# Order of the first loads, eight value groups ahead of the keys, and a last tile in three parts

## What was changed

- The gain row, tile 0 and the constants go through SyncE's queue; GpSimd's queue gets tiles 1 and 2, both halves of the value weights, tiles 3 to 7, key weights `kA`, then `kvB`. Tile 8 and the later ones go through SyncE's queue, where each is issued after later steps than before.
- Eight value groups, not five, run ahead of the first key group; the turns (`x_turn`), scalings and squares of later tiles are placed anew.
- TensorE multiplies the identity with `hTh` 3, 3 and 4 times after the first three turns; nobody reads the results (`bank(0)`).
- The gain vector is copied in two halves, and ScalarE executes a square of one element first.
- The last tile's down products are in parts of 512, 256 and 256 columns, each with its own addition and store.

```diff
-    LEAD = 5
-    FRONT = {e: e + LEAD for e in range(10)}
-    FRONT.update({11: 15, 13: 16, 15: 17, 17: 18, 19: 19})
+    LEAD = 8
+    WARM = (3, 3, 4)
+    V_AT = {e: e + 6 for e in range(2, 10)}
+    V_AT.update({11: 16, 13: 17, 15: 18, 17: 19})
+    XTURN_AT = {e: e + 7 for e in range(1, 10)}
+    XTURN_AT.update({11: 17, 13: 18, 15: 19})
...
+    LAST = [(6, 0, 512), (7, 512, 256), (4, 768, 256)]
...
 # TensorE
-        x_turn(0)
+        for e in range(3):
+            x_turn(e)
+            if e == 0:
+                PE.wait_ge(s_hT, 1)
+            for i in range(WARM[e]):
+                PE.matmul(bank(0), lhsT=ident[:], rhs=hTh[:, 0:4, 0:128], start=True, stop=True)
         v_group(0)
-        x_turn(1)
-        for e in range(1, LEAD):
-            if e > 1:
+        x_turn(3)
+        v_group(1)
+        v_group(2)
+        for e in range(3, LEAD):
+            if e + 1 < LEAD:
                 x_turn(e + 1)
             v_group(e)
-            if e == 1:
-                x_turn(2)
         for e in range(NE):
-            if e in FRONT:
-                if FRONT[e] + 1 < NE:
-                    x_turn(FRONT[e] + 1)
-                v_group(FRONT[e])
+            if e in XTURN_AT:
+                x_turn(XTURN_AT[e])
+            if e in V_AT:
+                v_group(V_AT[e])
             if e >= 2:
                 turn(e - 2)
             k_group(e)
...
+                if tile == NT - 1:
+                    for piece, (bk, c0, w) in enumerate(LAST):
+                        if piece == 2:
+                            PE.wait_ge(s_fin, tile)
+                        for j in range(NFC):
+                            ins = PE.matmul(bank(bk)[:, 0:w], lhsT=uT[j][:, i * 128:(i + 1) * 128],
+                                            rhs=WD[j][:, c0:c0 + w], start=(j == 0), stop=(j == NFC - 1))
+                        ins.then_inc(s_dmm, 1)
+                    continue
...
 # VectorE
+                if tile == NT - 1:
+                    DVE.wait_ge(s_x2l[tile % 2], 16 * (tile // 2 + 1))
+                    for piece, (bk, c0, w) in enumerate(LAST):
+                        DVE.wait_ge(s_dmm, tile + 1 + piece)
+                        v = x2t[tile % 2][:, c0:c0 + w]
+                        DVE.tensor_tensor(out=v, in0=bank(bk)[:, 0:w], in1=v, op=ALU.add).then_inc(s_fin, 1)
+                    continue
...
 # ScalarE
+        ACT.activation(out=early[:], in_=onesrow[0:1, 0:1], func=AF.Square)
         for e in range(4):
             x_square(e)
         for e in range(LEAD):
             v_copy(e)
-            x_square(e + 4)
+            if e < 4:
+                x_square(e + 4)
+            elif e == 6:
+                x_square(8)
...
 # GpSimd
-        load_x(0)
+        load_x(1)
+        load_x(2)
         load_w("vA", 0, 2)
-        load_x(1)
         load_w("vA", 1, 2)
...
-        for e in range(2, 4):
+        for e in range(3, 5):
             load_x(e)
...
         x_rstd(0)
-        load_x(4)
         load_x(5)
+        load_x(6)
         x_rstd(1)
+        load_x(7)
         load_w("kA")
-        load_x(6)
+        x_rstd(2)
         load_w("kvB")
...
 # SyncE
         def x_load(e):
-            SP.wait_ge(s_hs, e - 4)
+            SP.wait_ge(s_hs, 7 if e < 11 else e - 3)
...
         SP.dma_start(out=grow[:], in_=gmix).then_inc(s_gv, 16)
+        SP.dma_start(out=xt[0][:], in_=xe[0:128, :]).then_inc(s_x0, 16)
         SP.dma_start(out=cst[:], in_=consts).then_inc(s_cst, 16)
-        x_load(7)
         for e in range(LEAD):
             v_store(e)
-            x_load(e + 8)
+            if 5 <= e:
+                x_load(e + 3)
```

More of the change, by code:

```diff
@@ L130, in build_program @@
     qsB = at("qsB", [128, 1], F32, SM + 32)
+    early = at("early", [1, 1], F32, SM + 64)
     sinkexp = at("sinkexp", [128, 8], F32, SM + 96)
@@ L226, in build_program @@
     s_xld = [sem("xld%d" % i) for i in range(8)]
+    s_x0 = sem("x0")
     s_gv, s_cst, s_gbc = sem("gv"), sem("cst"), sem("gbc")
@@ L268, in build_program @@
     KAv = KAT[:].rearrange("p a (k b x c) -> p a k b x c", b=8, x=2, c=16)
-    NXP = 7
+    NXP = 8
     VONES = (0, 1, 5, 6, 18, 19)
@@ L297, in build_program @@
     GATE_AT = {n: [m // 8 for m in GMM_AT[n] if m % 8 == 7] for n in range(NA + NB)}
-    LEAD = 5
-    FRONT = {e: e + LEAD for e in range(10)}
-    FRONT.update({11: 15, 13: 16, 15: 17, 17: 18, 19: 19})
+    LEAD = 8
[4 more added lines that the diff above has]
+    XTURN_AT.update({11: 17, 13: 18, 15: 19})
+    XSCALE_AT = {e: e + 8 for e in range(9)}
+    XSCALE_AT.update({9: 17, 11: 18, 13: 19})
+    XSQ_AT = {0: (9,), 1: (10,), 2: (11,), 3: (12, 13)}
+    XSQ_AT.update({e: (e + 10,) for e in range(4, 10)})
     def gate_bank(g):
@@ L513, in branch @@
             if u == 0:
-                PE.wait_ge(s_xwy[c], 32 if c < NXP else 16)
+                PE.wait_ge(s_xwy[c], 32 if c > 0 else 16)
             if k < 2:
@@ L581, in pe_program @@
         for half in range(2):
-            ins = PE.matmul(bank(half), lhsT=onesrow[:], rhs=grow[:, half * 512:(half + 1) * 512],
-                            start=True, stop=True)
-        ins.then_inc(s_gbc, 1)
-        x_turn(0)
-        v_group(0)
-        x_turn(1)
-        for e in range(1, LEAD):
-            if e > 1:
+            PE.matmul(bank(half), lhsT=onesrow[:], rhs=grow[:, half * 512:(half + 1) * 512],
+                      start=True, stop=True).then_inc(s_gbc, 1)
+        for e in range(3):
[4 more added lines that the diff above has]
+                PE.matmul(bank(0), lhsT=ident[:], rhs=hTh[:, 0:4, 0:128], start=True, stop=True)
+        v_group(0)
+        x_turn(3)
[3 more added lines that the diff above has]
+            if e + 1 < LEAD:
                 x_turn(e + 1)
             v_group(e)
-            if e == 1:
-                x_turn(2)
         for e in range(NE):
-            if e in FRONT:
-                if FRONT[e] + 1 < NE:
-                    x_turn(FRONT[e] + 1)
-                v_group(FRONT[e])
+            if e in XTURN_AT:
+                x_turn(XTURN_AT[e])
+            if e in V_AT:
+                v_group(V_AT[e])
             if e >= 2:
@@ L835, in dve_program @@
         DVE.tensor_copy(out=ident[:], in_=identf[:]).then_inc(s_ident, 1)
-        DVE.wait_ge(s_gbc, 1)
-        DVE.tensor_copy(out=gvec[:], in_=bank(0, 2)).then_inc(s_scale, 1)
+        for half in range(2):
+            DVE.wait_ge(s_gbc, half + 1)
+            ins = DVE.tensor_copy(out=gvec[:, half * 512:(half + 1) * 512], in_=bank(half))
+        ins.then_inc(s_scale, 1)
         h_scale(0)
-        for e in range(LEAD + 1):
+        for e in range(LEAD):
             h_copy(e)
-            h_scale(e + 1)
+            if e + 1 < LEAD:
+                h_scale(e + 1)
         for e in range(NE):
[L843 to L847, removed]
+            if e in XSCALE_AT:
+                h_scale(XSCALE_AT[e])
+            if e in XTURN_AT:
+                h_copy(XTURN_AT[e])
             if e >= 1:
@@ L912, in x_square @@
         def x_square(e):
-            if e < NXP:
+            if e == 0:
+                ACT.wait_ge(s_x0, 16)
+            elif e < NXP:
                 ACT.wait_ge(s_xwy[e], 16)
@@ L1038, in silu @@
             ACT.activation(out=sgb[s][:], in_=bank(2 * s), func=AF.Silu).then_inc(s_silu, 1)
+        ACT.wait_ge(s_scale, 1)
+        ACT.activation(out=early[:], in_=onesrow[0:1, 0:1], func=AF.Square)
         for e in range(4):
@@ L1043, in act_program @@
             v_copy(e)
-            x_square(e + 4)
+            if e < 4:
+                x_square(e + 4)
+            elif e == 6:
+                x_square(8)
         for e in range(NE):
-            if e in FRONT:
-                v_copy(FRONT[e])
+            if e in V_AT:
+                v_copy(V_AT[e])
             if e >= 2:
@@ L1050, in act_program @@
             square(e)
-            if e in FRONT and FRONT[e] + 4 < NE:
-                x_square(FRONT[e] + 4)
+            for x in XSQ_AT.get(e, ()):
+                x_square(x)
             root(e)
@@ L1200, in pool_program @@
         x_rstd(0)
-        load_x(4)
         load_x(5)
+        load_x(6)
         x_rstd(1)
+        load_x(7)
         load_w("kA")
-        load_x(6)
+        x_rstd(2)
         load_w("kvB")
[L1207 to L1212, removed]
-        for e in range(NE):
[L1214 to L1218, removed]
+        for e in range(2):
+            v_ones(e)
+        for e in range(3, 8):
+            x_rstd(e)
+        for e in (5, 6):
+            v_ones(e)
+        x_rstd(8)
+        for e in range(NE):
+            for x in XSQ_AT.get(e, ()):
+                x_rstd(x)
+            if e in V_AT and V_AT[e] in VONES:
+                v_ones(V_AT[e])
             if 2 <= e < 10 and e % 2 == 0:
@@ L1348, in sp_program @@
         SP.dma_start(out=grow[:], in_=gmix).then_inc(s_gv, 16)
+        SP.dma_start(out=xt[0][:], in_=xe[0:128, :]).then_inc(s_x0, 16)
         SP.dma_start(out=cst[:], in_=consts).then_inc(s_cst, 16)
```

(15 more changed lines are left out.)

## The program it belongs to

```python
h = rms_norm(x, norm_mix)
proj = h @ w_in                      # q_a k_a v_a q_b k_b v_b g_a g_b
q_a, k_a = rms_norm(q_a), rms_norm(k_a)      # per head of 64
o_a = neighbourhood_attention(q_a, k_a, v_a, rpb_a)
q_b, k_b = rms_norm(q_b), rms_norm(k_b)
o_b = sliding_window_attention(q_b, k_b, v_b, sink_b, t5_table)
y = sigmoid(g_a) * (o_a @ w_branch_a) + sigmoid(g_b) * (o_b @ w_branch_b)
x = x + y @ w_out
h = rms_norm(x, norm_ffn)
x = x + (silu(h @ w_gate) * (h @ w_up)) @ w_down
```

## The kernel as it stood

| | before |
|---|---|
| time, median of 3 runs | 949.96 us (949.96 to 978.55) |
| profiled execution, its own time | 949.14 us |
| its span, slowest core (core 3) | 948.1 us |
| spans of the cores | 943.0 to 948.1 us |
| TensorE busy | 921.7 us (97%) |
| VectorE, ScalarE, GpSimd busy | 42%, 35%, 23% |
| TensorE busy in 0 to 25 us | 12.05 us |
| TensorE busy in 25 to 40 us | 10.35 us |
| TensorE busy in 40 to 80 us | 40.00 us |
| DMA share in 5 to 40 us | 0.97 to 1.07 |
| granted clock in 25 to 30, 35 to 40, 40 to 50 us | 0.70, 0.82, 0.92 |

### Its profile

How to read it: one execution, slowest core, us unless ns; L and a number is a source line. 1 busy time by engine, 2 the same in 40 slices (tenths; PEclk the granted TensorE clock), 3 DMA queues, 4 the chain that set the end, 5 groups by cost and what they waited for, 6 DMA issues and landing times.

```text
span 948.1 us, 16529 instructions; the slowest of 8 cores (943.0 to 948.1 us)
## 1 busy us (share of the span) xinstructions
PE 921.7 (97%) x5686; PEld 447.8 (47%) x5686; DVE 399.3 (42%) x622; ACT 332.3 (35%) x561; POOL 214.0 (23%) x290
## 2 busy tenths in 40 slices
PE   4799999999999999999999999999999999999998
PEld 2366654455554444444444444444444444444443
DVE  3466658676655656787734211122111111122211
ACT  3366556378887885122332210011101110011100
POOL 4233038833322423754412300000000000000000
PEclk9899999999999999999999999999999999999999
DMA  8977664388747863999786962200021000310012
GB/s 197 232 167 135 100 134 86 79 149 188 164 103 144 198 154 89 198 230 312 219 178 130 185 101 89 89 0 1 1 111 67 1 1 23 111 45 0 1 46 88
DMA packets 62978, 107.78 MB, mean 114 GB/s; under 512 B 21937, under 2 KB 37809, under 8 KB 62514
## 3 DMA queue, kind: packets, MB, share of 16 engines
q0 software_dynamic: 12384, 36.84, 24.3%
q1 hardware_dynamic: 50514, 69.89, 24.3%
HBM read 107.84 MB, written 27.83 MB: 143 GB/s over the span
## 4 chain that ended last, share of the span: by engine, by line
PE 90%; DMA 5%; issue 1%; DVE 1%; ACT 1%; POOL 1%; SPq 0%; DVEq 0%; ACTq 0%; POOLq 0%
PE ps L574 32%; PE ps L681 16%; PE ps L341 14%; PE ps L464 9%; PE ps L544 6%; DMA xt<-xe 3%; PE ps L520 3%; PE ps L528 3%; DMA gts<-sg 2%; PE ps L440 2%; PE ps L416 2%; PE ps L481 1%; PE ps L497 1%; PE ps L556 1%; PE ps L332 1%
## 5 line engine op out<-in xcount | busy, mean ns | idle before, releaser
L574 PE MATMUL ps<-hT,WGU 128*128 128x512 bf16 x1408 | 306.0, 379 | 0.0
L574 PEld LDWEIGHTS ps<-hT,WGU 128*128 128x128 bf16 x1408 | 137.6, 98 | 165.2
L1038 ACT ACTIVATE sgb<-ps 128x512 f32<-128x512 f32 x88 | 52.5, 597 | 359.9 <-PE ps L574 359.9
L831 DVE TENSOR_TENSOR uT<-ps,sgb 128x512 bf16<-128x512 f32 x88 | 60.9, 692 | 247.7 <-ACT sgb L1038 247.7
L681 PE MATMUL ps<-WD,uT 128*128 128x512 bf16 x704 | 152.6, 379 | 0.0
L464 PE MATMUL ps<-hT,wgr 128*128 128x512 bf16 x512 | 124.6, 380 | 1.6 <-ACT th L987 0.9
L681 PEld LDWEIGHTS ps<-WD,uT 128*128 128x128 bf16 x704 | 68.8, 98 | 83.1
L907 DVE TENSOR_TENSOR x2t<-ps,x2t 128x1024 f32<-128x1024 f32 x16 | 19.6, 1224 | 132.1 <-PE ps L681 132.1
L464 PEld LDWEIGHTS ps<-hT,wgr 128*128 128x128 bf16 x512 | 44.2, 98 | 56.6 <-issue 14.1
L1156 POOL TENSOR_SCALAR sg<-th 128x512 bf16<-128x512 f32 x64 | 41.7, 657 | 125.0 <-ACT th L987 65.5
L544 PE MATMUL ps<-Wout,yT 128*128 128x512 bf16 x256 | 60.3, 379 | 0.0
(11 more groups left out here) (107 smaller groups left out, 946.3 us busy)
## 6 DMA issues: line engine op xcount, KB each, us to landing
xt<-xe SPq DMA_DIRECT2D x29, 512.0 KB, 7.9
WGU<-w_gu POOLq DMA_DIRECT2D x22, 512.0 KB, 8.3
gts<-sg SPq DMA_DIRECT2D x64, 128.0 KB, 3.9
gl<-gts SPq DMA_DIRECT2D x32, 256.0 KB, 8.1
out<-xt SPq DMA_DIRECT2D x16, 512.0 KB, 8.2
x2t<-out SPq DMA_DIRECT2D x16, 512.0 KB, 3.3
out<-x2t SPq DMA_DIRECT2D x16, 512.0 KB, 2.6
WD<-w_dn POOLq DMA_DIRECT2D x22, 256.0 KB, 21.0
```

Source lines behind the costliest of these rows:

```text
L574: ins = PE.matmul(bank(2 * s + half), lhsT=WGU[j][:, half, c, :], rhs=hT[:, c, u * 512:(u + 1) * 512], start=(c == 0), stop=(c == 7))
L831: DVE.tensor_tensor(out=uT[j][:], in0=bank(2 * s + 1), in1=sgb[s][:], op=ALU.mult).then_inc(s_u, 1)
L1038: ACT.activation(out=sgb[s][:], in_=bank(2 * s), func=AF.Silu).then_inc(s_silu, 1)
```

## On the chip

Change in run time: +0.78%.

The change made the kernel slower: 957.0 us (956.35 to 957.21) beside 949.96 us, a ratio of 1.0078 with a 95% interval of 1.0065 to 1.0092, or 7.4 us. The prediction had been 943.0 us. One run in four of each kernel (978.55 us before, 1002.82 us after) was a slow one and is left out of the ratio.

What follows compares the result with a forecast made beforehand. The prediction took TensorE as the bound from about 50 us on, with the same work. 949.96 - 4.9 - 1.4 = 943.7 us, less another 0.7 us for the low clock, gave 943.0 us, range 938.5 to 947.5.

Steps and rivals of the forecast that it cites:

- More work is done when the key groups start: By 43.0 us, two more value groups (1.73 us each) and two more turns (0.61 us each) done: gain 4.9 us.
- Tile 8 ends last: First 45 us: last wait is for tile 8, issued after the sixth value group's copy; turn at 43.0 us.
- From about 50 us on TensorE is the bound: From about 50 us on, TensorE sets the time with the same work as before, apart from the tail.
- A slower kernel, 957 us, if tile 8 takes 18.44 us beside the key weights: Turn of tile 8 near 56 us, 8 us behind the work of before; about 957 us, no chance of its own.
- The ten matmuls that nobody reads cost nothing: After the first three turns, these matmuls fall into waits for the value weights and cost nothing.
- 0.7 us less, for value groups that run less at the low clock: In the value groups, shorter gaps mean less running at the low clock: another 0.7 us off.
- The tail saves 1.4 us: At the end, the last addition, a quarter of 1.23 us, gains 0.9 us; the smaller store saves 0.5 us.

## Review

### Why the prediction was wrong

Main cause: tiles 8 to 19 are issued too late. In the changed kernel SyncE issues tile 8 only behind the store of value tile 5, at 38.78 us, though its buffer is free from 8.9 us on, and tile 18 only 5.5 us before ScalarE comes to its square (17.7 us in the kernel before). With these loads alone put back to where they had been, the kernel took 1.0011 (0.9998 to 1.0025) instead of 1.0078 (1.0065 to 1.0092) times the kernel before: 6.4 of the 7.4 us lost. The forecast and the measured time lie 14 us apart, and these loads are 6.4 us of that; where the rest went stands behind the steps.

- *More work is done when the key groups start: two value groups and their turns.* Right but for one turn. The first key product starts at 41.6 us (before: 41.1 us), with eight value groups behind it. In the kernel before it was six, the five of `LEAD` and one more that the loop places ahead of the first key group, and seven turns against eight now. The prediction counted six turns before 43.24 us in the old kernel and so a second extra turn of 0.61 us that isn't there: its gain should have been 4.3 us, not 4.9 us.
- *Tile 8 ends last; it is issued at 33.5 us, lands in 5.5 us, and its turn starts 3.97 us later, at 43.0 us.* This step failed by its first term, the issue. The chain was right, and so were the two other terms: the landing took 5.39 us, and the turn started 3.98 us after it (44.17 to 48.15 us). The issue was mis-sized: 38.78 us instead of 33.5 us. It hangs on the copy of the sixth value group (37.37 us), and the value groups came later and slower than assumed. TensorE stood 3.8 us before the turn of tile 3, whose load was issued at 4.76 us and took 13.9 us, with two value groups behind it whose tiles were turned. Then it ran them at a granted clock of 0.66 in 20 to 30 us. Then it took one value group in 2.85 us (turns at 29.19, 32.04, 34.89 and 37.74 us), not in the 1.73 us and turn of TensorE's own work, since each tile goes turn, copy, scaling of the next, turn, in one circle through VectorE: 0.61 + 0.69 + 1.28 us and the gaps between them. So the turn of tile 8 came at 48.15 us, and the 4.9 us of expected gain were gone. With tiles 8 to 10 alone issued early, 5.3 us came back.
- *From about 50 us on TensorE is the bound.* This step failed too. It was read from the kernel before, where it is true (20.00 us busy in 60 to 80 us), and the change itself undid it: it moved the issue of every later tile closer to its use. In the slowest core ScalarE waited 3.54 us for tile 18, TensorE 2.22 us for ScalarE, and eight products behind that took 3.35 us instead of 1.89 us. This happened on three of the eight cores, the three slowest. With tiles 11 to 19 alone issued early, 2.7 us came back, and 1.1 us when they were put back on top of tiles 8 to 10; the intervals overlap in both comparisons. The prediction weighed only the first late tile, and had no term for the others, though the diff shows the wait and the place of all twelve loads.
- *A slower kernel, 957 us, if tile 8 takes 18.44 us beside the key weights.* The time came out so by luck: tile 8 took 5.39 us.
- *The ten matmuls that nobody reads cost nothing.* They took 3.9 us (1.44, 1.46 and 1.03 us) before the first value group at 16.89 us; no run took them out, so this stays open. That value group ran in 1.89 us, where the first one of the kernel before took 3.57 us, so the clock was at its higher level behind them. It didn't last: TensorE idled from 18.8 to 22.6 us, and seven products of the next value group took 3.19 us.
- *0.7 us less, for value groups that run less at the low clock.* No run shows this term. The mean granted clock in 20 to 30 us was 0.66 after the change and 0.83 before, and in 40 to 50 us 0.93 and 0.92.
- *The tail saves 1.4 us.* Right: the kernel before with the last tile in three parts alone gave a ratio of 0.9986 (0.9975 to 0.9997), 1.3 us.

Where the expected gain went, then, even with all tiles early: the moved value groups fill waits of the first 40 us, but the key stage doesn't get shorter by their time. With tiles 8 to 19 early the transfers are full until about 50 us (share 0.98 to 1.00), what waited for one value store ran 14.4 us after its issue, and with those stores cut short a further 2.4 us came back (0.9986 against 1.0011, with intervals that overlap by 0.0002). What is left there is the gain of the tail, 0.9986, and nothing of the moved groups. TensorE has five new stops in the key stage, 3.2 us on each core, of which 1.3 us stand in 90 to 128 us, and VectorE ends each of them, no transfer: the prediction had no term for the new places of squares, scalings and turns. The 3.2 us are most of the 3.9 us of work that moved out of the stage (two value groups of 1.73 us and a turn of 0.45 us), and it takes 85.6 to 85.7 us, as before. No run moved the places back. Added up, the 14 us are 6.4 us for the late loads and 2.4 us for the value stores, both from runs, and by estimate 3.2 us for the new stops, 0.7 us for the clock term and 0.6 us for the turn counted too much: 13.3 us. The Trainium skill, "DMA: Bandwidth & Descriptors", "Issuing engines are not separate DMA queues", says that transfers started by different engines run on the same 16 DMA engines and interleave. The runs agree: the store took 14.4 us while tiles came in on its own queue, SyncE's, and weights on GpSimd's.

That the low clock follows a stop is plain in the rows: after the stop of 3.8 us the mean granted clock was 0.66 in 20 to 30 us, and eight products of a value group took 2.53 us instead of 1.89 us, a part of them at the 1.2 GHz level. The Trainium skill, "TensorE: Matmul & The Clock Gate", "Part 1: The HAM clock gate", describes such a clock that falls when the engine idles; this case's trace agrees.

What stays open is why the slowest core loses more than its stage shows. In the run with all tiles early, core 7 started its query products only 0.9 to 2.3 us behind the others and ended 5.7 to 10.5 us behind them.

### What to carry to other kernels

When a change moves loads in an engine's program, write down for each of them when its buffer comes free, when it is issued, and when it is first used; the distance from issue to use must cover the slowest landing (9 us here for tile 18, with a median of 6.4 us on that core), for every load and not only the first. "TensorE is 100% busy from here on" is a fact about the old order of loads. And a queue that issues both loads and stores in order ties each load to the compute step that releases the store ahead of it: read that store as a part of the load's latency.

### What was not expected of the hardware

With all tiles issued early, a store of 130 KB needed 14.4 us from its issue until what waited for it ran, while the DMA share was 1.00 in 30 to 40 us. The first key product started at 38.3 to 42.5 us on every core of all eight kernels, whether six or eight value groups stood ahead of it.
